# A fused decoder block: one half of a row-vector product taken off TensorE, an eighth load buffer, and smaller steps around the second norm

**Trace summary.** How to read it: one execution, slowest core, us unless ns; L and a number is a source line. 1 busy time by engine, 2 the same in 40 slices (tenths; PEclk the granted TensorE clock), 3 DMA queues, 4 the chain that set the end, 5 groups by cost and what they waited for, 6 DMA issues and landing times.

```text
span 437.1 us, 5746 instructions; the slowest of 8 cores (434.3 to 437.1 us)
## 1 busy us (share of the span) xinstructions
PE 399.0 (91%) x2207; PEld 306.3 (70%) x2207; DVE 335.4 (77%) x488; ACT 255.4 (58%) x350; POOL 81.0 (19%) x69
## 2 busy tenths in 40 slices
PE   0477999999999999999899988999999999999993
PEld 0244778678877766788677767677678888888872
DVE  0383466998699999983799991879895999888694
ACT  3871465576931210627786644877474988786681
POOL 1000420000064584360088700000000000000000
PEclk9999999999999999999999999999998999999998
DMA  8999934845202883553975545998996899999951
GB/s 213 324 342 326 280 114 148 266 53 99 65 0 96 287 283 105 180 198 110 308 257 196 196 139 175 323 342 311 323 341 214 273 325 341 311 302 282 336 187 48
DMA packets 24569, 98.55 MB, mean 225 GB/s; under 512 B 1899, under 2 KB 6102, under 8 KB 18398
## 3 DMA queue, kind: packets, MB, share of 16 engines
q1 hardware_dynamic: 24542, 98.19, 69.7%
HBM read 96.09 MB, written 2.10 MB: 225 GB/s over the span
## 4 chain that ended last, share of the span: by engine, by line
PE 68%; DMA 12%; DVE 11%; ACT 4%; issue 2%; SPq 2%; DVEq 0%; ACTq 0%
PE pp L903 18%; PE pp L905 17%; PE pp L904 17%; DMA region<-in_w_ffn_down 4%; DVE rounded L464 4%; PE pp L898 4%; DMA region<-in_w_ada 3%; DMA region<-in_x 2%; DMA region<-in_w_both_uq 2%; PE pp L1060 2%; PE pp L1141 1%; PE pp L1156 1%; PE pp L1129 1%; PE pp L1131 1%; PE pp L1176 1%
## 5 line engine op out<-in xcount | busy, mean ns | idle before, releaser
L903 PE MATMUL pp<-rounded,rounded 128*128 128x512 f32 (+2 forms) x404 | 161.5, 400 | 2.7 <-DVE rounded L464 1.8
L905 PE MATMUL pp<-rounded,rounded 128*128 128x512 f32 (+2 forms) x404 | 155.1, 384 | 0.0
L904 PE MATMUL pp<-rounded,rounded 128*128 128x512 f32 (+2 forms) x404 | 155.0, 384 | 0.0
L464 DVE TENSOR_TENSOR rounded<-region,rounded 128x1024 fp32r<-128x1024 f32 (+1 forms) x114 | 137.0, 1250 | 19.9 <-ACT rounded L456 19.7
L456 ACT ACTIVATE rounded<-region 128x1024 fp32r<-128x1024 f32 (+1 forms) x118 | 116.1, 1026 | 40.6 <-PE pp L905 31.0
L903 PEld LDWEIGHTS pp<-rounded,rounded 128*128 128x128 f32 x404 | 75.9, 188 | 31.0 <-issue 12.3
L905 PEld LDWEIGHTS pp<-rounded,rounded 128*128 128x128 f32 x404 | 75.8, 188 | 15.6
L904 PEld LDWEIGHTS pp<-rounded,rounded 128*128 128x128 f32 x404 | 76.0, 188 | 15.4 <-issue 1.7
L1488 DVE TENSOR_SCALAR_CACHE_REDUCE region<-region,ss 128x1024 bf16<-128x1024 f32 x32 | 40.9, 1279 | 1.1
L898 PE MATMUL pp<-ident,region 128*128 128x128 f32 x178 | 25.9, 291 | 9.3 <-DVE region L1361 5.2
L898 PEld LDWEIGHTS pp<-ident,region 128*128 128x128 f32 x178 | 20.9, 148 | 17.6 <-DVE region L1361 9.2
(11 more groups left out here) (239 smaller groups left out, 483.5 us busy)
## 6 DMA issues: line engine op xcount, KB each, us to landing
region<-in_w_ada SPq DMA_DIRECT2D x24, 1024.0 KB, 10.9
region<-in_w_in SPq DMA_DIRECT2D x17, 1024.0 KB, 6.9
region<-in_w_gate_up SPq DMA_DIRECT2D x16, 1024.0 KB, 7.7
region<-in_w_ffn_down SPq DMA_DIRECT2D x11, 1024.0 KB, 16.0
region<-in_w_gate_up SPq DMA_DIRECT2D x8, 768.0 KB, 7.3
region<-in_x SPq DMA_DIRECT2D x9, 512.0 KB, 8.9
region<-in_w_out SPq DMA_DIRECT2D x4, 1024.0 KB, 14.3
region<-in_w_branch_rec SPq DMA_DIRECT2D x2, 1024.0 KB, 8.3
```

Of the source, the lines that this page charges most:

```text
L464: engine.tensor_tensor(p["lo"], p["raw"], p["hi"].bitcast(F32), ALU.subtract).then_inc(lo_dve if name == "dve" else lo_pool, 1)
L903: pe.matmul(out, ah, bh, start=start, stop=False)
L904: pe.matmul(out, ah, bl, start=False, stop=False)
L905: return pe.matmul(out, al, bh, start=False, stop=stop)
```

**Starting point.**

| what | before |
|---|---|
| time, median of 3 runs (lowest to highest) | 439.6 us (439.05 to 440.1) |
| the profiled execution's own time | 438.82 us |
| span of its slowest core (all cores 434.3 to 437.1) | 437.1 us |
| TensorE busy | 399.0 us, 91% |
| VectorE busy | 335.4 us, 77% |
| ScalarE busy | 255.4 us, 58% |
| GpSimd busy | 81.0 us, 19% |
| moved by DMA | 98.55 MB, mean 225 GB/s |
| ScalarE, mean of a 128x1024 split (L456) | 1026 ns |
| granted TensorE clock of the cores | 0.987 to 0.992 |

**Reference program.**

```python
def reference(x, c, w_ada, ...):
    c_act = jax.nn.silu(c)
    mod = (c_act @ w_ada + b_ada)[:, None, :]
    sh1, sc1, g1, sh2, sc2, g2 = jnp.split(mod, 6, axis=-1)
    h = rmsnorm(x, norm1_w) * (1.0 + sc1) + sh1
    proj = h @ w_in
    cq, k, v, ki, wi, rq, rf, ri, rg, gates = jnp.split(proj, IN_POINTS, axis=-1)
    cq = rmsnorm(cq, q_norm_w)
    ...   # q, qi from cq; top-256 sparse attention with a T5 bias
    attn = dsa_attention(q, k, v, qi, ki, wi, rel_bias)
    rec = hgrn2(rq, rf, ri, lower_bounds)   # gated linear recurrence
    rec = rmsnorm(rec, rec_norm_w) * jax.nn.silu(rg)
    g_attn, g_rec = jnp.split(jax.nn.sigmoid(gates), 2, axis=-1)
    x = x + g1 * ((g_attn * (attn @ w_branch_attn) + g_rec * (rec @ w_branch_rec)) @ w_out)
    h2 = rmsnorm(x, norm2_w) * (1.0 + sc2) + sh2
    ffn = (jax.nn.silu(h2 @ w_ffn_gate) * (h2 @ w_ffn_up)) @ w_ffn_down
    return rmsnorm(x + g2 * ffn, final_norm_w)
```

**Modification.** ScalarE multiplies each 128x1024 half chunk of the early half by the activated vector's column, GpSimd adds the sixteen results into two running sums that lie in the (later) bias tile, and TensorE sums over the partitions once, with four small products by ones. The half chunks have half-size slots of their own, the loads stand in a new order, and the bias load and the gate loads wait for the one sum. The eighth chunk of ada1 gets a slot of its own (V1). The last four blocks of the output product are computed for one half of the columns and then for the other, so x1 is formed by halves; the two halves of the mean are joined in ScalarE's square root; the h2 blocks come in groups of one, three and four. The final norm joins its mean in the same way. The filler transposes and some waits are moved to suit.

```diff
+    early_sum = bias8[:, :, :].rearrange("p h c -> p (h c)")
...
-               "S0": O_SG, "S1": O_SG + SLOT}
+               "S0": O_SG, "S1": O_SG + SLOT, "V1": O_VV + SLOT}
     offsets.update({f"B{i}": O_HI + SLOT * i for i in range(6)})
     offsets["E0"] = O_X + 3 * SLOT
     full_of = {s: i for i, s in enumerate(offsets)}
     slot_full = [sem(f"slot_full{i}") for i in range(len(offsets))]
-    fills, tenant = [0] * len(offsets), {}
+    for half, whole, off in (("CA", "C0", O_ACC), ("CB", "S0", O_ACC + PIECE), ("CX", "S1", O_X + 5 * PIECE), ("R0a", "R0", O_RAW), ("R0b", "V1", O_RAW + PIECE),
+                             ("R1a", "R1", O_RAW + SLOT), ("R1b", "B5", O_RAW + SLOT + PIECE)):
+        offsets[half], full_of[half] = off, full_of[whole]
+    fills, tenant = [0] * len(slot_full), {}
...
-        chunk(("ada1", k), ("A2", "A3", "A0", "A1", "C0", "S0", "S1", "A0")[k], (1, 2 * D), rows_of(w_ada, k, 1, 0, 2 * D), summed=(rows_summed, k + 1))
+        chunk(("ada1", k), ("A2", "A3", "A0", "A1", "C0", "S0", "S1", "V1")[k], (1, 2 * D), rows_of(w_ada, k, 1, 0, 2 * D), summed=(rows_summed, k + 1))
...
-    for k in range(KD):
-        ada_chunk(k, 0, ("C0", "C0", "C0", "R0", "R1", "C0", "R0", "R1")[k], (early_summed, k + 1))
-    GATE_SLOTS = ("R0", "R1", "C0", "A0", "A1")
+    for half, before in (("CA", "C0"), ("CB", "C0"), ("R0a", "R0"), ("R0b", "R0"), ("R1a", "R1"), ("R1b", "R1")):
+        tenant[half] = tenant[before]
+    tenant["CX"] = (vt8_full, 1)
+    for i, slot in enumerate(("CA", "CB", "CA", "CB", "CX", "CA", "R0a", "R0b", "R1a", "R1b", "CB", "CX", "CA", "CB", "CX", "CA")):
+        k, hf = divmod(i, 2)
+        chunk(("early", i), slot, (D,), w_ada[k * P:(k + 1) * P, (2 + hf) * D:(3 + hf) * D], summed=(ada_scaled, i + 1) if i < 2 else (ada_added, i - 1))
+    SCALED = (0, 1, 2, 3, 4, 5, 10, 11, 6, 7, 12, 8, 9, 13, 14, 15)
+    tenant["C0"], tenant["R0"], tenant["R1"] = (ada_added, 14), (ada_added, 6), (ada_added, 8)
+    GATE_SLOTS = ("R0", "R1", "A0", "C0", "A1")
...
-        load(*[("ada1", k) for k in range(4, 7)], ("first", 0), ("ada1", 7), ("first", 1), "kv", "uq")
+        load(*[("ada1", k) for k in range(4, KD)], ("first", 0), ("first", 1), "kv", "uq")
         sp.wait_ge(rows_summed, 7)
         sp.dma_start(lbr, T["lb_logits"].rearrange("(o l) c -> o l c", o=1).broadcast_to([P, 2, RW])).then_inc(lb_loaded, 16)
         sp.dma_start(mask_wide.bitcast(I32), T["level_masks"].rearrange("p (u t) -> p u t", u=8)).then_inc(lb_loaded, 16)
-        load(("rf", 0), ("rf", 1))
+        load(("early", 0), ("early", 1), ("rf", 0), ("rf", 1))
         sp.wait_ge(rows_cleared, 1)
         for part in range(2):
             sp.dma_start(late_rows[part][0:97:32, :], T["b_ada"][:, (2 + 2 * part) * D:(4 + 2 * part) * D].rearrange("o (s c) -> (o s) c", s=4)).then_inc(row_bias_loaded, 16)
-        load(("ada2", 0), ("ri", 0))
+        load(("early", 2), ("early", 3), ("ri", 0))
         sp.wait_ge(brow_ready, 1)
         sp.dma_start(bias_d, brow.unsqueeze(1).broadcast_to([NH, P, 384])).then_inc(stored, 16)
-        load(("ri", 1), *[("ada2", 2 * k) for k in range(1, 3)])
+        load(("ri", 1), *[("early", i) for i in (4, 5, 10, 11, 6, 7, 12, 8, 9)])
+        load(*[name for name, _, _ in late[:2]])
+        load(*[("early", i) for i in (13, 14, 15)])
+        load(*[name for name, _, _ in late[2:4]])
         sp.wait_ge(stored, 16)
+        sp.wait_ge(early_summed, 1)
         sp.dma_start(bias8[:, :, :], bass.AP(bias_d.tensor, P - 1, [[383, P], [384 * P, NH], [1, 256]])).then_inc(bias_loaded, 16)
-        load(*[("ada2", 2 * k) for k in range(3, KD)])
-        load(*[name for name, _, _ in late])
+        load(*[name for name, _, _ in late[4:]])
...
+        def add_early(i):
+            total = early_sum[:, i % 2 * D:(i % 2 + 1) * D]
+            pool.wait_ge(ada_scaled, SCALED.index(i) + 1)
+            if i >= 4:
+                pool.wait_ge(ada_added, i - 3)
+            pool.tensor_tensor(total, total, chunks[("early", i)]["dst"], ALU.add).then_inc(ada_added, 1)
...
+        def forget(group):
+            four = sg[:, 4 - 4 * group:8 - 4 * group, :]
+            pool.wait_ge(rf_read, 4 * group + 4)
+            link(pool.tensor_tensor(four, four, one_lb.unsqueeze(1).broadcast_to([P, 4, RW]), ALU.mult))
+            pool.tensor_tensor(four, four, lb.unsqueeze(1).broadcast_to([P, 4, RW]), ALU.add).then_inc(f_ready, 1)
+
+        RI = chunks[("ri", 0)]["pieces"] + chunks[("ri", 1)]["pieces"]
+        add_early(2)
+        add_early(3)
+        split_lo(pool, "pool", RI[0])
+        add_early(4)
+        split_lo(pool, "pool", RI[1])
+        add_early(5)
         pool.wait_ge(lb_ready, 1)
-        for n in range(NT):
-            t = OWN - n
-            pool.wait_ge(rf_read, n + 1)
-            link(pool.tensor_tensor(sg[:, t, :], sg[:, t, :], one_lb, ALU.mult))
-            pool.tensor_tensor(sg[:, t, :], sg[:, t, :], lb, ALU.add).then_inc(f_ready, 1)
-            if n in (1, 3):
-                for e in chunks[("ri", n // 2)]["pieces"]:
-                    split_lo(pool, "pool", e)
+        forget(0)
+        split_lo(pool, "pool", RI[2])
+        split_lo(pool, "pool", RI[3])
+        forget(1)
+        for i in range(6, 2 * KD):
+            add_early(i)
...
-        act.wait_ge(rows_summed, 2)
+        act.wait_ge(rows_summed, KD)
+        act.activation(mod_rows, bank[7], ACT.Copy).then_inc(rows_kept, 1)
         first_hi(0)
         first_hi(1)
-        act.wait_ge(rows_summed, KD)
-        act.activation(mod_rows, bank[7], ACT.Copy).then_inc(rows_kept, 1)
...
+        def scale_early(i):
+            c = chunks[("early", i)]
+            act.wait_ge(slot_full[c["slot"]], c["full"])
+            act.activation(c["dst"] if i >= 2 else early_sum[:, i * D:(i + 1) * D], c["dst"], ACT.Copy, scale=c_act[:, i // 2:i // 2 + 1]).then_inc(ada_scaled, 1)
+
+        scale_early(0)
+        scale_early(1)
...
+        scale_early(2)
+        scale_early(3)
...
+        scale_early(4)
         act.wait_ge(lb_ready, 1)
         act.wait_ge(k_lo_ready, 1)
         for q in range(2):
             for n in range(4 * q, 4 * q + 4):
                 act.wait_ge(*(tile_full(0, n)))
                 act.activation(sg[:, OWN - n, :], tile_bank(0, n), ACT.Sigmoid).then_inc(rf_read, 1)
-            for e in chunks[("ri", q)]["pieces"]:
-                split_hi(act, e)
+            first, second = chunks[("ri", q)]["pieces"]
+            split_hi(act, first)
+            if q == 0:
+                scale_early(5)
+            split_hi(act, second)
+            for i in SCALED[8:13] if q else SCALED[6:8]:
+                scale_early(i)
         def keep_values(n):
             act.wait_ge(*(tile_full(1, n)))
             act.activation(vv[:, token_tile(1, n), :], tile_bank(1, n), ACT.Copy).then_inc(ri_read, 1)
 
         for n in range(4):
             keep_values(n)
+        scale_early(13)
         for n in range(1, NT):
-            act.wait_ge(f_ready, n + 1)
+            act.wait_ge(f_ready, n // 4 + 1)
             act.activation(g_log[:, OWN - n, :], sg[:, OWN - n, :], ACT.Ln).then_inc(g_ready, 1)
+            if n == 3:
+                scale_early(14)
         split_hi(act, LATE[0])
+        scale_early(15)
...
-        act.activation(rstd[:, 30:31], ss[:, 31:32], ACT.Sqrt).then_inc(root_ready, 1)
+        act.wait_ge(squared, 3)
+        act.activation(rstd[:, 30:31], ss[:, 37:38], ACT.Sqrt, scale=1.0 / D, bias=ss[:, 31:32]).then_inc(root_ready, 1)
         act.wait_ge(cols2_full, 1)
         act.activation(mod[:, 16:32], bank[5][:, 8:24], ACT.Copy).then_inc(mod2_ready, 1)
-        gate_rows(1, g2_row, 6)
-        for x in range(2):
-            act.wait_ge(h2_ready, 4 * x + 4)
-            act.activation(h2_hi[:, 4 * x:4 * x + 4, :], h2_raw[:, 4 * x:4 * x + 4, :], ACT.Copy).then_inc(h2_hi_ready, 1)
-        for e in LAST[AHEAD + 12:AHEAD + 16]:
-            split_hi(act, e)
+        for g, ks in enumerate(NORM2):
+            if g == 2:
+                gate_rows(1, g2_row, 6)
+                for e in LAST[AHEAD + 12:AHEAD + 16]:
+                    split_hi(act, e)
+            act.wait_ge(h2_ready, ks[-1] + 1)
+            act.activation(h2_hi[:, ks[0]:ks[-1] + 1, :], h2_raw[:, ks[0]:ks[-1] + 1, :], ACT.Copy).then_inc(h2_hi_ready, 1)
...
-            keep_turning((0, 0, 0, 12, 12, 3)[k - 2], 5)
+            keep_turning((0, 0, 7, 6, 5, 3)[k - 2], 5)
...
-        def sum_early(k):
-            c = chunks[("ada2", 2 * k)]
-            pe.wait_ge(slot_full[c["slot"]], c["full"])
+        def sum_early():
+            pe.wait_ge(ada_added, 2 * KD - 2)
             for s in range(4):
                 strip, cols = slice(32 * s, 32 * s + 32), slice(s * HALF, (s + 1) * HALF)
-                last = pe.matmul(bank[3][strip, :], c_wide[:, k, :], c["dst"][:, 0, cols], start=k == 0, stop=k == KD - 1)
+                last = pe.matmul(bank[7][strip, :], ones[:, 0:32], early_sum[:, cols], start=True, stop=True)
```

(116 more changed lines are left out.)

**Predicted.** TensorE was taken to be mostly without idle time where the change acts, so time removed from its queue counts. 2.5 + 8 - 5 + 3.5 + 0.5 = 9.5 us took 439.6 to about 430.1 us, range 425 to 435.5.

**After the run.** The edit cost 1.6% of the run time.

The changed kernel takes 446.31 us (446.05 to 446.79), the kernel before it, timed on the same chips, 439.33 us: a ratio of 1.0157 with a 95% interval of 1.0139 to 1.0175. Slower by 7 us, or 1.6%, where 9.5 us of gain were forecast. The profiled execution took 446.44 us; its slowest core spans 444.7 us, and the cores' granted TensorE clock is 0.968 to 0.976, where it was 0.987 to 0.992.

A forecast was written before the change was run, and what follows sets the result against it.

The forecast's parts named there:

- eighth buffer: Load of w_both_uq, issued at 47.97 us because its buffer held a w_ada chunk, is issued earlier: 2.5 us gained.
- early sums: Seven of TensorE's eight early sums, 1.00 us each, go with the restarts behind them: about 8 us gained.
- new waits: Before the recurrence's query product, GpSimd's additions, ScalarE's in-order wait for late chunks and the later gate load: 5 us lost.
- second norm: Between output and feed-forward products, halves hide two 0.69 us VectorE steps and three groups allow an earlier start: 3.5 us gained.
- the end: The kernel's end loses one or two small steps: 0.5 us gained.
- strongest adverse case: In-order ScalarE and GpSimd queues and scarce half buffers delay splits and gate loads 15 us: about 442 us; slower 0.04.
- Its second half: In the strongest adverse case, saturated feed-forward loads keep the rest of the gain, giving about 442 us.

**Why the prediction was wrong.**

It said 430.1 us, in a range of 425 to 435.5; the kernel took 446.3 us against 439.3 before. The sum was 2.5 us for the eighth buffer, 8 us for seven early sums less on TensorE, less 5 us for new waits, 3.5 us at the second norm and 0.5 us at the end.

- **The step that failed: 5 us for the new waits.** By the trace they cost about 17 us, an estimate. After the change TensorE idles 13.0 us between 185 and 240 us, where it idled 1.2 us before, and when it starts again its granted clock is 0.50 and 0.52 in two stretches of 5 us and 0.84 and 0.79 in those that follow, which is 5.2 us more by its busy time; 13.0 - 1.2 + 5.2 = 17.0. The low clock was no term of the sum at all.
- **The main cause of the slowdown is the order of the loads.** SyncE issued the first gate chunk only behind the bias load, which waits for TensorE's one early sum; it was issued at 209.49 us, ScalarE could split it at 219.86 us, and TensorE stood 4.76 us. With three gate loads put ahead of that wait, and nothing else changed, the kernel took 439.5 us instead of 446.3 us. The prediction named this wait, but priced it together with the others.
- **What took the forecast gain is GpSimd's additions against VectorE, and ScalarE's order.** The prediction placed the last addition near 192 us (its own figures, 169.24 us and ten times 2.4 us, give 193) and took its cost for queueing alone. It ended at 196.08 us, and in truth a 1024-column addition of 2.4 us holds up VectorE's operations with two inputs in on-chip memory: a 128x1 addition took 2.00 us instead of 0.28. Four short scans took 4.29 us instead of 1.73; part of that is the seven 128x512 operations of GpSimd that the additions push back onto them, since the scans still took 3.07 us with the last four additions cut to one column. The rule in the Trainium skill, page SBUF — State Buffer, section Who interferes with whom, says that a VectorE instruction with two inputs in SBUF contends with a GpSimd instruction that reads SBUF, and that whichever comes first keeps the shared pair for its whole instruction. The runs agree: with the last four additions cut in four parts each, beside the same work the 128x1 operation took 0.33 us instead of 2.00 us.
- **The two hid each other.** At the same time as those additions ran, ScalarE waited 13.0 us in its order for a late chunk, with TensorE's next split behind it. With one of the two taken away, the low part of the query product's second block still began between 198.6 and 200.9 us (199.3 us in the changed kernel), and the time showed almost nothing: 445.0 us with the last four additions cut to one column, 446.6 us with the first split ahead of the late chunk. In both the gate loads were still late. With the gate loads first and the scalings moved behind the splits the kernel took 439.8 us; with those additions cut too, 430.2 us. Those 9.6 us are nearly all the contention in that order, as no engine waited for GpSimd's results there: the scans alone fall from 7.64 to 1.36 us, and the low clock behind the wait of 7.03 us that they cause has, by busy time, 3.95 x 0.50 + 5.00 x 0.15 = 2.7 us of the rest, an estimate.
- **The early sums were judged rightly, and slightly too low.** TensorE reached the transposes behind the input product 10.5 us earlier (177.77 for 188.27 us), of which the eighth buffer has 0.7 us, so 9.8 us for the eight sums taken out there; the one new sum gives 1.1 us back. Taking out TensorE's work was not the error; where its replacement and TensorE's earlier start fell was.
- **The eighth buffer: 2.5 us forecast, 0.7 us measured.** The load was indeed issued earlier, at 39.10 instead of 47.97 us, but the DMA engines were busy 99% of the time from 20 to 55 us (98% before), TensorE waited for w_first until 49.13 us instead, and its clock was 0.70 from 50 to 55 us. VectorE's search began at 123.07 us, before at 123.73 us.
- **The second norm: 3.5 us forecast, about 0.8 us measured.** From the end of the output product to the feed-forward's second block TensorE's lag shrinks from 7.9 to 7.1 us. The first half of the product was ready early, but VectorE was splitting weights until 332.73 us, then waited 0.79 us for ScalarE's square ahead of the second half, as the new order has it, and the granted clock was 0.63 and 0.69 in the two stretches of 5 us from 335 to 345 us, where before the change only one, from 330 to 335 us, stood at 0.66.
- **The end: 0.5 us forecast, 0.2 us measured.** From the last half's first step to the scaled output VectorE took 2.80 us, before 3.03 us.
- **The strongest adverse case was right in part and was given 4 chances in 100.** It said that in-order queues and scarce buffers hold back the splits and the gate loads by 15 us, for 442 us. It lacked the contention and the low clock, and 446.3 us lies 4 us above it. Its second half, saturated feed-forward loads that keep the rest, did not show: the lag is 8.2 us at the recurrence's first level and 7.6 us at the end.

That the kernel with the gate loads first, the scalings behind the splits and the last four additions cut comes out at 430.2 us, the number forecast, is chance. The forecast was 14.5 us of gains less 5 us of waits. Measured, the gains are 9.8 - 1.1 for the sums, 0.7, 0.8 and 0.2 us, in all 10.4 us; that kernel has almost no waits and leaves part of four blocks out of the modulation. So the gains were priced 4 us too high, at the eighth buffer and the second norm, and the waits 12 us too low.

**What to carry to other kernels.**

Before moving work to GpSimd, list what VectorE runs at that time: in this kernel additions of 2.4 us cost nothing beside a search of one-input reductions, and beside four two-input scans on the critical path three of them turned 1.36 us into 7.64 us. Look also at what they push back in GpSimd's own order. When a load is made to wait for a new event, look at every load behind it in the same queue, and put those that don't depend on it first. Where two engines are late for the same consumer, repairing one may show almost nothing, as here; then an experiment has to take both away.

**What the runs showed of the hardware.**

- VectorE's two-input operations wait for the GpSimd operation in progress: a 128x1 addition took 0.16 us with GpSimd idle and 2.00 us beside a 1024-column addition; four 128x128 scans took 1.36 us with the additions cut to one column and 7.64 us beside three of them. GpSimd pays too: in the changed kernel its additions in that stretch took 2.92 to 3.35 us, against 2.4 us. The search itself did not move: its 32 reductions of 1024 columns have a mean of 1279 ns in both kernels, with GpSimd idle in part of it before and nearly always busy after. The Trainium skill, page SBUF — State Buffer, section Who interferes with whom, states that an instruction with at most one SBUF input outside the 2-port modes does not contend, which is what this row shows.
- One operation of that stretch has a single input in the profile and was still held: the 128x1024 comparison with bf16 output took 2.74 us, and 0.75 us with the additions cut. The same section of that page of the Trainium skill counts tensor_scalar among the operations that can enter a 2-port mode and then contend; the row agrees with it.
- A wait costs TensorE more than its length. After the idle time of 5.34 us its first products ran at a granted clock of 0.50, the level of 1.2 GHz; in the kernel with the gate loads first, the scalings behind the splits and the additions cut, all stretches from 190 to 235 us are at 1.00, with waits of up to 0.8 us.

What was not tried: a kernel with all of the work done and the additions placed clear of the scans. So it stays open how near to 430.2 us a complete kernel can come. Nor were the additions cut with the gate loads first and ScalarE's order left as it was, so the share of ScalarE's order by itself is not shown.
